# All sixteen modulation tiles of the first norm on TensorE, squares added on VectorE, weight sums in units of three pairs

**Profile.** One profiled execution on the slowest core, in us unless ns is written; L12 is line 12 of the kernel. 1 busy time (PEld: TensorE's weight loads), 2 busy tenths in 40 slices (PEclk: granted clock), 3 DMA queues, 4 the chain that ended last, 5 costly groups with the idle time before them and its releaser, 6 DMA issues.

```text
span 2801.2 us, 38392 instructions
## 1 busy us (share of the span) xinstructions
PE 2693.1 (96%) x15048; PEld 2500.9 (89%) x15048; DVE 1966.3 (70%) x2995; ACT 1136.2 (41%) x1759; POOL 327.6 (12%) x243
## 2 busy tenths in 40 slices
PE   5999999999988999999999999999999989999999
PEld 5999999998986899999999999999997875788887
DVE  7887877784558597877787878787888667643333
ACT  3233232346447634332323424242436857532222
POOL 2101011010012521010101210000021410100000
PEclk8999999999999999999999999999999999999999
DMA  9898989512130047989897485454522110233333
GB/s 374 181 263 235 276 240 264 143 58 67 53 67 1 1 133 213 261 211 292 207 288 185 157 195 171 142 175 126 170 68 83 53 53 1 68 94 101 91 99 104
DMA packets 141633, 417.87 MB, mean 149 GB/s; under 512 B 11664, under 2 KB 12816, under 8 KB 140560
## 3 DMA queue, kind: packets, MB, share of 16 engines
q1 hardware_dynamic: 80544, 235.07, 25.6%
q0 software_dynamic: 43056, 113.25, 18.8%
q10 hardware_dynamic: 17856, 67.12, 7.0%
HBM read 413.29 MB, written 115.34 MB: 189 GB/s over the span
## 4 chain that ended last, share of the span: by engine, by line
PE 77%; DVE 12%; DMA 6%; issue 3%; ACT 2%; POOL 0%; ACTq 0%; SPq 0%; DVEq 0%; POOLq 0%
PE banks L677 10%; PE banks L679 10%; PE banks L681 10%; PE banks L765 7%; PE banks L767 7%; PE banks L766 7%; PE banks L684 5%; PE banks L688 5%; PE banks L686 5%; DMA raw<-sums 3%; DVE banks L1997 2%; DMA mraw<-in_wmn 2%; DVE tmp L2264 1%; PE banks L1210 1%; PE banks L1049 1%
## 5 line engine op out<-in xcount | busy, mean ns | idle before, releaser
L1339 ACT ACTIVATE wh<-raw 128x1024 fp32r<-128x1024 f32 (+3 forms) x230 | 219.9, 957 | 775.1 <-PE banks L681 452.5
L1992 DVE TENSOR_TENSOR wl<-raw,wh 128x1024 fp32r<-128x1024 f32 (+3 forms) x248 | 273.4, 1102 | 169.1 <-ACT wh L1339 168.1
L1997 DVE SCALAR_TENSOR_TENSOR banks<-mraw,scb 128x1024 f32<-128x1024 f32 x240 | 304.6, 1269 | 20.6 <-DMA mraw<-in_wmn 16.9
L677 PE MATMUL banks<-hh,wh 128*128 128x384 f32 x1056 | 270.8, 337 | 10.0 <-DVE wl L1992 9.8
L679 PE MATMUL banks<-hl,wh 128*128 128x384 f32 x1056 | 269.8, 336 | 0.0
L681 PE MATMUL banks<-hh,wl 128*128 128x384 f32 x1056 | 269.8, 336 | 0.0
L677 PE MATMUL banks<-xh,wh 128*128 128x384 f32 x880 | 231.7, 344 | 21.8 <-DVE xl L2256 12.0
L1404 ACT ACTIVATE wh<-raw 128x512 fp32r<-128x512 f32 x162 | 124.5, 774 | 264.8 <-DMA raw<-sums 108.9
L679 PE MATMUL banks<-xl,wh 128*128 128x384 f32 x880 | 225.6, 337 | 0.0
L681 PE MATMUL banks<-xh,wl 128*128 128x384 f32 x880 | 225.4, 337 | 0.0
L765 PE MATMUL banks<-xh,wh 128*128 128x384 f32 x612 | 207.6, 339 | 12.5 <-DVE wl L2062 12.5
(11 more groups left out here) (425 smaller groups left out, 5952.9 us busy)
## 6 DMA issues: line engine op xcount, KB each, us to landing
mraw<-in_wmn ACTq DMA_DIRECT2D x120, 512.0 KB, 5.9
raw<-sums SPq DMA_DIRECT2D x108, 512.0 KB, 5.9
raw<-in_w SPq DMA_DIRECT2D x76, 512.0 KB, 3.6
sums<-in_w POOLq DMA_DIRECT2D x18, 1536.0 KB, 10.2
sums<-in_w POOLq DMA_DIRECT2D x9, 3072.0 KB, 18.5
sums<-in_w POOLq DMA_DIRECT2D x36, 768.0 KB, 9.9
sums<-sums POOLq DMA_DIRECT2D x36, 768.0 KB, 9.5
a<-in_w SPq DMA_DIRECT2D x54, 512.0 KB, 4.6
```

Source lines behind the costliest of these rows:

```text
L677: pe.matmul(bank(h), W, tokens(rh, h), start=(k == 0), stop=False)
L1339: act.activation(wh[slot][:, 0:nk * P], raw[slot][:, 0:nk * P], ACT.Copy).then_inc(hi_done, 1)
L1992: dve.tensor_tensor(wl[slot][:, 0:nk * P], raw[slot][:, 0:nk * P], wh[slot][:, 0:nk * P].bitcast(F32), ALU.subtract).then_inc(lo_done, 1)
L1997: return dve.scalar_tensor_tensor(B67[:], tile, 1.0, scv[:, s, :], ALU.mult, ALU.mult, accum_out=out)
```

**Timings so far.**

- median of 3 runs: 2797.39 us (2796.07 to 2799.54)
- the profiled execution's own time: 2802.96 us
- its span: 2801.2 us
- TensorE busy (matmul): 2693.1 us, 96%
- VectorE busy: 1966.3 us, 70%
- ScalarE busy: 1136.2 us, 41%
- GpSimd busy: 327.6 us, 12%
- first product of the first FFN starts: 57.23 us

**Computes.**

```python
sc, scc = silu(c), silu(c_ctx)
m  = (sc  @ w_mod[i] + b_mod[i]).reshape(.., 9, 1024)   # latent tokens
mc = (scc @ w_mod[i] + b_mod[i]).reshape(.., 9, 1024)   # context tokens

def modulate(h, g, m, k):        # h * rsqrt(mean(h*h) + eps) * g, then
    return rms_norm(h, g) * (1 + m[3 * k + 1]) + m[3 * k]

def half_ffn(x, g, m, k, w1, w3, w2):
    h = modulate(x, g, m, k)
    return x + 0.5 * m[3 * k + 2] * ((silu(h @ w1) * (h @ w3)) @ w2)
```

**Patch.** The shift and scale tiles are all multiplied on TensorE, from tiles laid out for it in DRAM, the scale tiles first, into two separate banks; the broadcast conditioning vector `scb0` is no longer loaded or activated ahead of x. VectorE adds the squares of the first norm (all eight, so that TensorE sums them with one product for each stretch of tokens), adds the bias of scale, and forms `tmp` of the first four chunks before it waits for shift. ScalarE splits the first two weight tiles after `rstd` instead of before the norm. GpSimd waits for the last group of shift tiles and then makes weight sums in units of three pairs, seven DMAs each, where a round of six pairs had eleven; the loads of sums wait for the unit and not for the round.

```diff
-PE_MINI = (1, 3, 5, 7, 9, 11, 13)
-DVE_MINI = (0, 2, 4, 6, 8, 10, 12, 14, 15)
-MINI_GROUPS = ((0, 1, 2), (3, 4, 5, 6), (7, 8, 9, 10), (11, 12, 13), (14, 15))
+SCALE_MINI, SHIFT_MINI = tuple(range(8, 16)), tuple(range(8))
+MINI_GROUPS = ((8, 9), (10, 11, 12), (13, 14, 15), (0, 1, 2, 3), (4, 5, 6, 7))
...
-SUM_DMAS = 11
+SUM_DMAS, SUM_PAIRS = 7, 3
...
@@ SyncE @@
-                    if q == 0:
-                        sp.wait_ge(sum_landed, sums_landed(f, g))
+                if q == 0 and i % SUM_PAIRS == 0:
+                    sp.wait_ge(sum_landed, sums_landed(f, g, i))
...
-            sp.dma_start(scb0[:], dr["ccb"]).then_inc(scb_landed, 16)
             sp.dma_start(x[:], dr["x"]).then_inc(x_landed, 16)
-            for j in range(2 * KC):
-                src = dr["wmk"][PE_MINI.index(j)] if j in PE_MINI else dr["wmn"][j]
-                sp.dma_start(mini[j][:], src).then_inc(mini_landed[group(j)], 16)
-                if j == KC:
-                    sp.dma_start(con[:], dr["con"]).then_inc(con_landed, 16)
-                if j in (10, 12):
-                    s = j // 2 - 5
-                    sp.dma_start(raw[s][:, 0:D], dr["w13"][s]).then_inc(raw_landed[s], 16)
+            sp.dma_start(con[:], dr["con"]).then_inc(con_landed, 16)
+            for j in SCALE_MINI:
+                sp.dma_start(mini[j][:], dr["wmk"][j]).then_inc(mini_landed[group(j)], 16)
+            for s in range(2):
+                sp.dma_start(raw[s][:, 0:D], dr["w13"][s]).then_inc(raw_landed[s], 16)
+            for j in SHIFT_MINI:
+                sp.dma_start(mini[j][:], dr["wmk"][j]).then_inc(mini_landed[group(j)], 16)
@@ TensorE @@
             def norm_sums(n, segs):
-                pe.wait_ge(ssq_acc, 7 * (n + 1))
+                pe.wait_ge(ssq_acc, squares_before(n) + 7 + (n == 0))
+                if n == 0:
+                    for a, b, _s in segs:
+                        mm = pe.matmul(NP[:, a:b], cst("ones"), ssq[:, a:b], start=True, stop=True)
+                    mm.then_inc(norm_sum, 1)
+                    return
...
-            for j in PE_MINI:
-                if j == 11:
+            for q, js in enumerate(MINI_GROUPS):
+                if q == 2:
                     pe.wait_ge(con_landed, 16)
                     norm_sums(0, SEGS)
...
+                pe.wait_ge(mini_landed[q], 16 * len(js))
+                for j in js:
+                    out = B6[:, 2 * j - 16:2 * j - 14] if j in SCALE_MINI else B7[:, 2 * j:2 * j + 2]
+                    for k in range(KC):
+                        mm = pe.matmul(out, mini[j][:, k * P:(k + 1) * P], sc[:, k, :], start=(k == 0), stop=(k == KC - 1))
+                if js[-1] in (SCALE_MINI[-1], SHIFT_MINI[-1]):
+                    mm.then_inc(mini_mm, 1)
@@ ScalarE @@
                 act.activation(rstd[:, 0:ns], sq[0][:, 0:ns], ACT.Exp, scale=-0.5).then_inc(rstd_ready, 1)
+                if n == 0:
+                    split_hi(0, 0, 0, KC)
+                    split_hi(1, 1, 0, KC)
+                    act.wait_ge(mini_dot, 1)
...
-            act.wait_ge(scb_landed, 16)
-            act.activation(scb0[:], scb0[:], ACT.Silu).then_inc(scb_ready, 1)
...
-            split_hi(0, 0, 0, KC)
-            split_hi(1, 1, 0, KC)
@@ VectorE @@
-            for q, j in enumerate(DVE_MINI):
...
-                    dot(mini[j][:], s, scb0, M[:, j, s:s + 1]).then_inc(mini_dot, 1)
-                if q in (6, 7):
-                    split_lo(q - 6, q - 6, KC)
+            def start_shift():
+                split_lo(0, 0, KC)
+                split_lo(1, 1, KC)
+                dve.wait_ge(mini_mm, 2)
+                start_mods(0, B7).then_inc(mini_dot, 1)
+                dve.wait_ge(mini_dot, 1)
+
+            for j in range(KC):
+                dve.wait_ge(sq_done, j + 1)
+                if j == 0:
+                    dve.tensor_copy(ssq[:], sq[0][:]).then_inc(ssq_acc, 1)
+                else:
+                    dve.wait_ge(ssq_acc, j)
+                    dve.tensor_tensor(ssq[:], ssq[:], sq[j % 2][:], ALU.add).then_inc(ssq_acc, 1)
...
+            chain(start_mods(KC, B6))
             prep(0)
-            norm(0, SEGS, lambda s: None)
+            norm(0, SEGS, lambda s: s == 0 and start_shift())
@@ GpSimd @@
             def weight_sums(f, g):
...
+                for i, n in sum_units(f, g):
+                    base = 16 * SUM_DMAS * SUM_AT_UNIT[f, g, i]
+                    tile = dr["w13"][row + 2 * i:row + 2 * (i + n)].rearrange("(i q) p c -> q p i c", q=2)
+                    to = dr["sums"][r][:, i:i + n]
+                    S = [to[:, :, q, :] for q in range(4)]
+                    pool.wait_ge(sum_landed, base)
+                    pool.dma_start(S[0], tile[1][:, :, 0:512]).then_inc(sum_landed, 16)
+                    pool.dma_start(S[1], tile[0][:, :, 0:512]).then_inc(sum_landed, 16)
+                    pool.dma_start(to[:, :, 2:4, :].rearrange("p i b c -> p i (b c)"), tile[0]).then_inc(sum_landed, 16)
+                    pool.wait_ge(sum_landed, base + 16 * 3)
+                    pool.dma_start(S[0], tile[1][:, :, 512:D], accum_op=ALU.add).then_inc(sum_landed, 16)
+                    pool.dma_start(S[2], tile[1][:, :, 0:512], accum_op=ALU.add).then_inc(sum_landed, 16)
+                    pool.wait_ge(sum_landed, base + 16 * 5)
+                    pool.dma_start(S[1], S[0], accum_op=ALU.add).then_inc(sum_landed, 16)
+                    pool.wait_ge(sum_landed, base + 16 * 6)
+                    pool.dma_start(S[3], S[1], accum_op=ALU.add).then_inc(sum_landed, 16)
...
-            add_squares(0, T)
+            pool.wait_ge(mini_landed[4], 16 * len(MINI_GROUPS[4]))
             for g in (1, 2, 3):
                 weight_sums(0, g)
```

More of the change, by code:

```diff
@@ L132, in comb_count, with sum_units, sums_landed @@
     return 5 * s + COMB_ORDER.index(name) + 1
-SUM_DMAS = 11
-def sums_landed(f, g):
-    return 16 * SUM_DMAS * (SEVEN_ROUNDS.index((f, g)) + 1)
+SUM_DMAS, SUM_PAIRS = 7, 3
+def sum_units(f, g):
+    return [(i, min(SUM_PAIRS, GROUPS[f][g] - i)) for i in range(0, GROUPS[f][g], SUM_PAIRS)]
+SUM_AT_UNIT = {}
+for _f, _g in SEVEN_ROUNDS:
+    for _i, _n in sum_units(_f, _g):
+        SUM_AT_UNIT[_f, _g, _i] = len(SUM_AT_UNIT)
+def sums_landed(f, g, i):
+    return 16 * SUM_DMAS * (SUM_AT_UNIT[f, g, i] + 1)
 def mod_places():
@@ L269, in build @@
         gmini = [at("gmini0", [P, 4, D], H + 4 * D), at("gmini1", [P, 4, D], H)]
-        scb0 = at("scb0", [P, 2, D], HID + 2 * HC * T - 3 * T)
         scb = at("scb", [P, 2, D], SQ)
@@ L518, in unnormed, with squares_before @@
             return (hxh, hxl) if n in (2, 5) else (uxh, uxl)
+        def squares_before(n):
+            return 7 * n + (n > 0)
         def shift(n):
@@ L614, in _ @@
             sp.dma_start(par[:], dr["par"]).then_inc(par_landed, 16)
-            sp.dma_start(scb0[:], dr["ccb"]).then_inc(scb_landed, 16)
             sp.dma_start(x[:], dr["x"]).then_inc(x_landed, 16)
-            for j in range(2 * KC):
-                src = dr["wmk"][PE_MINI.index(j)] if j in PE_MINI else dr["wmn"][j]
-                sp.dma_start(mini[j][:], src).then_inc(mini_landed[group(j)], 16)
-                if j == KC:
-                    sp.dma_start(con[:], dr["con"]).then_inc(con_landed, 16)
-                if j in (10, 12):
-                    s = j // 2 - 5
-                    sp.dma_start(raw[s][:, 0:D], dr["w13"][s]).then_inc(raw_landed[s], 16)
+            sp.dma_start(con[:], dr["con"]).then_inc(con_landed, 16)
[5 more added lines that the diff above has]
+                sp.dma_start(mini[j][:], dr["wmk"][j]).then_inc(mini_landed[group(j)], 16)
             for s in range(2):
                 if s:
-                    sp.wait_ge(mini_dot, 2 * len(DVE_MINI))
-                    sp.wait_ge(mini_mm, 1)
+                    sp.wait_ge(mini_mm, 2)
                 sp.dma_start(gmini[s][:], dr["wmn"][16 + 4 * s:20 + 4 * s].rearrange("t p n -> p t n")).then_inc(gmini_landed, 16)
@@ L1350, in take_scb @@
             def take_scb(n, buf):
-                act.wait_ge(scb_landed, 16 * n + 16)
+                act.wait_ge(scb_landed, 16 * n)
                 act.activation(buf[:], buf[:], ACT.Silu).then_inc(scb_ready, 1)
@@ L1448, in square @@
                 if j >= 2:
-                    act.wait_ge(ssq_acc, 7 * n + j - 1)
+                    act.wait_ge(ssq_acc, squares_before(n) + j - 1)
                 elif n and j == 0:
-                    act.wait_ge(ssq_acc, 7 * n)
+                    act.wait_ge(ssq_acc, squares_before(n))
                 elif n:
@@ L2001, in dot_mod @@
                 dve.wait_ge(mod_landed[m % 2], 16 * (m // 2) + 16)
-                dve.wait_ge(scb_ready, vec_n + 1)
+                dve.wait_ge(scb_ready, vec_n)
                 for q in range(2):
@@ L2082, in dot_half @@
                         dve.wait_ge(mod_landed[m % 2], 16 * (m // 2) + 16)
-                        dve.wait_ge(scb_ready, (1 if f == 0 else f + 2) + 1)
```

(24 more changed lines are left out.)

**Predicted.** VectorE's dot products were taken to bound the start and TensorE the rest; moving the dots was to bring the first product 13.5 us earlier, to 43.7 us, and that gain to the end: 2784 us, between 2777 and 2792.

**Effect.** About level: a run takes 0.5% more time than it did.

The changed kernel takes 2817.41 us (median of 8 runs, 2807.79 to 2825.47); the kernel before, in 8 runs, 2801.97 us (2796.07 to 2810.84). The ratio is 1.005, with a 95% interval of 1.0029 to 1.0071: the kernel became slower by about 15 us, where 2784 us was forecast.

What follows compares the result with a forecast made beforehand.

Steps and rivals of the forecast that it cites:

- What bounds the start: Before the first product: VectorE's eighteen dot products bind until 57.23 us; without them landing and TensorE bind, first product at 43.7 us.
- Four tiles are 32 products: TensorE's modulation tiles at the start: four tiles take 4 us at the later pace or 7 us at the earlier one.
- Whether the gain reaches the end: Behind the first product: TensorE, busy 96% of the span, bounds the kernel, so the 13.5 us gained should reach the end.
- either of two paces: TensorE's modulation tiles: 32 products in 4 us (later pace) or 7 us (earlier pace), so TensorE is done at 39 to 44 us.
- The last shift tiles: Landing at the start: 12.7 MB lie ahead of the last shift tile, so it lands at about 35 us.
- the squares: First norm: freed from GpSimd's pace, the squares end near 20 us and don't bind.
- the way from the last tile to the first product: Start, after the modulation tiles: bias, two halves of `xh` and of `xl` add 2.7 us.
- A shorter pause of TensorE: Stretch at half clock: shorter TensorE idle time may spare at most 2.6 us; later weight waits may take as much back.
- The weight sums: GpSimd's sums: bytes stay the same; half a round is ready near 96 us, so the need near 144 us is met.
- The strongest way to the other side: Second norm: eight longer sum units end 40 us after its squares are due, giving 2810 us; slower by over 0.2%: 0.07.

**Why the prediction was wrong.**

**What bounds the start.** It said that VectorE's eighteen dot products bound the start, and that without them landing and TensorE would, with the gain of the first product reaching the end. The bound did move to TensorE, but with far more work there than was forecast: the first product came at 72.32 us, where 43.7 us was forecast and 57.23 us had been measured before.

**The step that failed: "Four tiles are 32 products".** It took the rows of TensorE's modulation products as eight records a tile. They are sixteen: a float32 product leaves two weight loads and two matmul records, as the kernel before showed with 112 records for seven tiles (16, 64 and 32 in its three stretches). So the row of 32 records in 3.96 us, taken as four tiles, was two. Sixteen tiles are 256 records. They took 17.20 us and 34.45 us, 51.65 us in all, so TensorE, which started at 15.3 us, was done at 69.5 us and not at 39 to 44 us. The Trainium skill, in "FP8 and Floating Point Precision", section "TensorE Precision Notes", says that true FP32 takes four passes through the array; the traces show two records for each float32 product, and cannot show how many passes are in one.

**This is the main cause of the measured slowdown, and it was shown.** TensorE's work on the sixteen tiles holds up the first product: with four of the eight products of each tile left out, and all else as changed, the first product came at 45.69 us and the kernel took 2783.18 us against 2817.41 us. That start lies in the forecast range of 42 to 47 us. That the time lies beside the forecast 2784 us is luck: the start was 11.5 us earlier than before and the time 18.6 us lower than the 2801.82 us before, because the weight sums in units help as well, and the forecast had begun from a median of 2797.39 us. In the changed kernel the start is 15.1 us later than before, and the time 15.4 us longer. That the two agree is partly chance too, since the change has this part that helps.

**Whether the gain reaches the end.** The forecast let the whole gain of the first product reach the end, and the medians don't bear that out. With units in both, half the products on TensorE gave a first product 11.5 us earlier than the old norm (45.69 against 57.14 us) and a time only 5.1 us lower (2783.18 against 2788.24 us). With rounds in both it came 9.3 us earlier (47.92 against 57.23 us), and the time was 2798.32 us against 2797.47 us. The starts are those of one execution each, and what took the gain back isn't located. So the forecast would have been too low a time even with eight records a tile, but for the gain of the units.

**The pace.** The forecast gave TensorE either of two paces, and both were real: about 0.11 us a record at the full clock and 0.21 us at 1.2 GHz (granted clock 0.50). All but some 4 us of the work ran at the slower pace. At 0.11 us throughout, 256 records would be 28 us, so the clock accounts for about 23 us, an estimate from those rows. The Trainium skill, "TensorE: Matmul & The Clock Gate", section "What's actually happening", says that half rate is the default and that activity releases it. This trace agrees for the dense products of the FFN, which got the full clock 4 to 5 us after they began, but the clock fell at about 38.9 us under a TensorE that never paused. The fast stretch had come right behind the wide products of the sum of squares; with products of 512 columns put between the tiles the clock fell as well, at about 38.4 us, and with the weight sums put back into rounds no fast stretch came before the first product. So the reason is open.

**The steps that held.** The last shift tiles landed at about 36 us (forecast 35), the squares ended at 20.65 us (forecast near 20), the way from the last tile to the first product took 2.8 us (forecast 2.7). The squares' earliness bought nothing, as TensorE summed them only at 32.38 us, behind five tiles. A shorter pause of TensorE was to spare up to 2.6 us of the stretch at half clock behind the first product. TensorE paused for 2.79 us instead of 12.03 us, with the clock already down, and the stretch was 4.2 us instead of 5.2 us, so about 0.5 us was spared, an estimate.

**The weight sums.** The forecast said that the units of three pairs keep the bytes of the rounds of six and are ready long before their need; the first was ready at 92.5 us, forecast 96. It gave the units no term of their own in the sum, and missed a gain. With units put into the kernel before and nothing else changed, it took 2788.24 us against 2801.82 us. The other way round, putting rounds back into the changed kernel cost 4.7 us, which is inside the scatter, and putting them back into the kernel with half the products 15 us. In the profiles of the kernel before and of the one with units alone, TensorE's idle time fell from 11.7 to 6.0 us over the first FFN and from 10.2 to 4.6 us over the next stage in which sums are made. The changed kernel doesn't repeat this, with 10.8 and 10.3 us idle there, so the fall may be one execution's. That the sums' DMAs in finer units collide less with the weight loads would fit the gain, but was only argued. Why the units gave less in the changed kernel isn't settled; its runs lie up to 10 us to either side of their median.

**The strongest way to the other side** was that units overrun the squares of the second norm, for a time of 2810 us. At the second norm GpSimd had been free for 16.69 us when the squares came. At the fourth they did overrun: GpSimd began the squares at 1563.33 us though ScalarE had made the first at 1547.29 us, and ScalarE waited 5.44 us once.

```profile
1563.33 1.31 POOL L2889 COPY ssq<-sq 128x768 f32<-128x768 f32 x1
1564.73 0.85 ACT L1469 ACTIVATE sq<-x 128x768 f32<-128x768 f32 x1 [5.44 <-POOL ssq L2889]
```

TensorE's idle time over that stage was 4.5 us against 4.1 us before, so it cost next to nothing. The slower time came by another way, one that the forecast didn't name.

**The account.** With the units in place, the norm's part of the change cost 29 us (2817.41 - 2788.24); with rounds in place, 20.3 us (2822.10 - 2801.82), of which 15 to 18 us are the later first product. The units gave 13.6 or 4.7 us back. So the sum of +15.4 us is a loss at the start of at least 15 us with a gain later. The profiled executions, one of each kernel, hint at where the two readings part. From the first product to the end the kernels with rounds took nearly the same whatever their start: 2744.0 us before, 2743.8 us in the changed kernel with rounds, 2743.0 us with half the products. With units it was 2739.2 us in the changed kernel, 2740.6 us with half the products and 2724.5 us in the kernel before. So in these executions the start alone is the difference with rounds, though the medians above show less; with units some 15 us more lie behind the first product, where the kernel before gained more from them than the changed one. Why isn't shown.

**What to carry to other kernels.**

Before work is moved to an engine, count its records in the trace against the products in the code, and multiply the whole count by the slower of the paces that the trace shows. Here the kernel before had 64 records in 13.81 us, and 256 at that pace are 55 us of TensorE ahead of the first product; they took 51.65 us. Free one engine only as far as the other has room: VectorE's dots and TensorE's products had shared the sixteen tiles, and afterwards VectorE stood idle for 42 us of the start while TensorE was the bound. A gain at the start can be lost behind it: here 5.1 us of 11.5 us reached the end. Time two independent parts of a change apart, since one can hide what the other does.

**What the runs showed of the hardware.**

- A float32 product of 128x128 weights with two columns makes two records, at about 0.11 us each at the full clock and 0.21 us at half clock: 1.8 to 3.4 us for a tile of eight products. VectorE's dots of such a tile took 1.23 us for each of the two vectors, 2.7 us with the steps between them. The two engines are nearly equal in this work when TensorE is slow.
- In the kernel before, a dot took 2.6 to 2.9 us as long as GpSimd was adding the squares (until 30.19 us), and 1.23 us from 31.36 us on. With the weight sums in units GpSimd was done at 31.40 us, and the first dot of 1.24 us began at 32.66 us.
- The granted clock fell to 0.50 at about 38.9 us under a TensorE that was busy in every stretch, and at about 38.4 us with 512-column products put between the tiles. In one execution 176 records took 37.55 us, the half-clock pace, while the column read 1.00.
- Accumulating DMAs in DRAM in units of half the size, with the same bytes, made the kernel before 0.5% faster, though there the first round had been ready (149.2 us) 8.7 us before its first load was issued (157.9 us).
